# Plan and order of the first mixer's projections: whole-width modulation items, a shared start, and the outer product after the loop

## The chip, the cores and the metric

One core of one Trainium2 chip. The metric is the device time of one execution in microseconds (us). TensorE is called PE in the rows, its weight loads PEld, VectorE DVE, ScalarE ACT, GpSimd POOL and SyncE (which only issues DMAs) SP.

## The reference

A two-layer block on 512 latent and 256 context tokens of width D = 1024, in float32. What concerns the change is the first half of layer 0, cut to its core:

```python
mod_lat = jnp.split((silu(c) @ w_ada[l] + b_ada[l]), 6, axis=-1)      # and mod_ctx from c_ctx
h = modulate(rmsnorm(x, g_mix[0]), mod[0], mod[1])
u = h @ w_in                                   # 1024 -> 3072: value | gate | pool
a = u[..., :1024] * sigmoid(u[..., 1024:2048])
a = silu(layernorm(dwconv(a, w_dw, b_dw, taps=31)))
p = (centred_mean(u[..., 2048:]) - u[..., 2048:]) @ w_pool + b_pool
y = concat([a, p * pool_scale]) @ w_out        # 2048 -> 1024
```

After it come layer 0's mixture of experts, the mLSTM mixer of layer 1, and layer 1's experts. The vectors `mod` have 6 parts of 1024 for each of 2 layers. Those of parts 0 and 1 of layer 0 are made at the very start; the other ten are made in pieces later.

## The kernel before, in words

The kernel is written by hand for each engine: one instruction stream for each, tied by semaphores. An engine carries out its stream in order, so whatever stands behind a wait waits too.

**Stage.** The change lies in the stage from about 45 us to 309 us. All 768 tokens stand as columns, and 1024 channels are 8 blocks of 128 partitions (KD = 8). The start makes the modulated tokens `hTx` from `hT` (`modulated` on ScalarE for block 3, `modulated_x0` on VectorE for the other seven), their rounded part `aTh` (`tokens_high`, ScalarE) and the remainder `aTl = hTx - aTh` (`tokens_low`, VectorE). Weights are split in the same way: `abh` by ScalarE (`unit_high`), `abl` by GpSimd (`low(u)`). A product of float32 quality is then three products: high by high, high weights by low tokens, and low weights by high tokens.

**Units.** There are 24 units (value, gate, pool for each of 8 channel blocks: `V0 G0 P0` to `V7 G7 P7`), each 48 matmuls on TensorE (8 blocks, 2 column cuts of 512 and 256, 3 products), by the function `unit`. After gate i, ScalarE takes the sigmoid, and VectorE multiplies it with the value (`gated_rows(i)`, which stands inside the convolution of block i-1, at its tap 25) and runs the 31-tap convolution of block i (27 taps on VectorE and 4 on ScalarE and GpSimd; 31 on VectorE in the last block). After pool unit i, ScalarE evicts, and GpSimd makes the windowed means. `p0` to `p7` are the products with `w_pool`, into the same PSUM banks as the pool units, each followed by an eviction on ScalarE.

**Items.** `s0` to `s11` are items of the modulation vectors: 8 blocks deep and 256 columns wide, from one buffer of 1 MB (`item_at(n)` is the same place for n < 12), 4 items to a vector. The stationary operand is `scT[:, k, :]`, 2 columns wide, so each product fills only 2 output partitions. SyncE loads item i+1 when item i's matmuls are done (`sp.wait_ge(u_mm, i + 1)`, L487). The item's function is `mods(n)`. Before, an item's 256 columns are cut in four of 64, and the four go to the output partitions 0, 32, 64 and 96.

**Order.** The list `AB_ORDER` gives TensorE's order, and ScalarE and SyncE walk the same list. An entry behind a pool unit or a `p` waits on TensorE until that one is evicted. Two other places use matmuls of this narrow form. At the kernel's start, `spread` sends four 512-column products to the four partition groups, and then

```python
for r in range(8):
    bias(ps[32 * (r // 2):32 * (r // 2) + 2, 0, UW * (r % 2):UW * (r % 2) + UW], r)
```

sends eight 256-column products, two in a row to each group.

**End of the stage.** TensorE sums the convolution's blocks 0 to 3 over the channels (`group_sums`, needs no late work), then blocks 4 to 7 (needs the convolution's end), and the layer norm follows. `pooled_half(1, ...)` is the second half of the output product `@ w_out`, its blocks 8 to 11 standing between `p4` and `p7`, one behind each.

Of the kernel before, what the change touches and what calls it, by code (L numbers as in the profile page):

```python
# [23 lines left out]
F32 = mybir.dt.float32  # L24
F32R = mybir.dt.float32r
I32 = mybir.dt.int32
ALU = mybir.AluOpType
# [3 lines left out]
P = 128  # L31
D = 1024
KD = D // P
# [51 lines left out]
C_SEL = 600  # L85
# [48 lines left out]
def program(nc, x, c, ctx_in, c_ctx, w_ada, b_ada, g_mix, g_ffn, g_final, w_in_ab, w_dw_a, b_dw_a, ln_g_a, ln_b_a,  # L134
# [15 lines left out]
    with es:  # L150
# [235 lines left out]

            return ps[32 * c:32 * c + 2, VBANK[w], VCOL[w]:VCOL[w] + UW]

        def quarter_ps(j, q):

            return ps[32 * q:32 * q + 2, VBANK[0], VCOL[0] + UQ * j:VCOL[0] + UQ * j + UQ]

        vstage = [at(o, UW) for o in (42448, 42704, 42960, 43120, 36976, 37232, 29696, 49520, 48256, 50432)]

        A_XM, A_XC = 6144, 6144 + KE * XM
# [347 lines left out]
        def _(pool):  # L743
# [5 lines left out]
            n = 0  # L749
# [13 lines left out]
                assert n == POOL_LOW[u]  # L763

            low(0)
            pool.wait_ge(md_v, MD_V_END)
            low(1)
            low(2)
            pool.wait_ge(rc_in, 16)
# [244 lines left out]
        def _(pe):  # L1014
# [58 lines left out]
            def mods(n):  # L1073

                pe.wait_ge(u_in[I_SEM[n]], arrived(n))
                src = item_at(n)
                w, j = n // 4, n % 4
                l, r = VECTORS[w]
                if n == 12:
                    pe.wait_ge(x_new, tiles_of(1)[-1][1] + 1 - NT)  # L1080
                if n == 24:
                    pe.wait_ge(u_ev, 5)
                if n == 32:
                    pe.wait_ge(aA, 4 * 14 + 1)
                if n == 36:
                    pe.wait_ge(x_new, tiles_of(3)[-2][1] + 1 - NT)
                if w < 3:
                    row = C_SEL + 2 * ((6 * l + r) * 4 + j)
                    for k in range(KD):
                        for q in range(4):  # L1090
                            mm(quarter_ps(j, q), scT[:, k, :], src[:, k, UQ * q:UQ * q + UQ], k == 0, False)
                    for q in range(4):
                        ins = mm(quarter_ps(j, q), cst[:, row:row + 2], bada[:, UQ * q:UQ * q + UQ], False, True)
                    ins.then_inc(u_mm, 1)
                    return
                for i in range(2):
# [330 lines left out]
            def weight_rests(u, start, last):  # L1427

                pe.wait_ge(pool_s, POOL_LOW[u])
                for k in range(KD):  # L1430
                    for o, toks in halves(start):
                        ins = mm(o, abl[u % SLOTS][:, k, :], aTh[:, k, toks], False, last and k == KD - 1)
                return ins

            def unit(u, start):

                s = u % SLOTS
                pe.wait_ge(ab_act, high_done(u))
                for k in range(KD):
                    if u == 0:  # L1440
                        pe.wait_ge(md_a, MD_A["h", k])
                    for o, toks in halves(start):
                        mm(o, abh[s][:, k, :], aTh[:, k, toks], k == 0, False)
                if u == 0:
                    weight_rests(u, start, False)
                for k in range(KD):
                    if u == 0:
                        pe.wait_ge(md_v, MD_V["l", k])
                    for o, toks in halves(start):
                        ins = mm(o, abh[s][:, k, :], aTl[:, k, toks], False, u == 0 and k == KD - 1)  # L1450
                if u:
                    ins = weight_rests(u, start, True)
                ins.then_inc(ab_use, 1)

            def mixed(k, t):
                return catT[:, k, t * P:(t + 1) * P]

            for kind, i, before in AB_ORDER:
                if kind in ("value", "gate"):
                    if kind == "value" and i:  # L1460
                        pe.wait_ge(glu_done, i)
                    unit(3 * i + UNIT[kind], 2560 + S * UNIT[kind])
                    continue
                if before:
                    pe.wait_ge({"pool": bp_rdy, "pooled": p_rdy}[before[0]], before[1] + 1)
                if kind == "mods":
                    mods(i)
                if kind == "pool":
                    unit(3 * i + UNIT[kind], 0)
                if kind == "pooled":  # L1470
                    g, q = i // 2, i % 2
                    if i == 0:
                        pe.wait_ge(wp_in, 16)
                    pe.wait_ge(pool_s, POOL_DONE[2 * g + 1])
                    for k in range(2):
                        for o, toks in halves(0):
                            ins = mm(o, wpool[:, 2 * g + k, q * P:(q + 1) * P], pooled[(2 * g + k) % 4][:, toks], k == 0, k == 1)
                    ins.then_inc(pg_mm, 1)
                    if i == 4:
                        pe.wait_ge(glu_done, KD)  # L1480
                        pe.wait_ge(p_rdy, 4)
                        for half in range(2):
                            pe.wait_ge(wo_in[half], 16)
                    if i >= 4:
                        pooled_half(1, mixed, wo_at, KD + i - 4, KD + i - 3)

            pe.wait_ge(p_rdy, KD)
            for half in range(2):
                pe.wait_ge(wo_in[2 + half], 16)
# [198 lines left out]
        def _(act):  # L1688
# [14 lines left out]
            def vector_store(w):  # L1703

                act.wait_ge(u_ev, w + 1)
                l, r = VECTORS[w]
                for o in range(2):
                    dst, src = mods_d[l, o, r * D:(r + 1) * D].rearrange("(c n) -> c n", n=UW), vstage[w][o::32, :]
                    if w < 3:
                        dst = mods_d[l, o, r * D:(r + 1) * D].rearrange("(j q n) -> q j n", q=4, n=UQ)  # L1710
                        src = src.rearrange("q (j n) -> q j n", n=UQ)
                    act.dma_start(dst, src).then_inc(u_st[ST_OF[w]], 16)

            def norm(n, t, j):

# [258 lines left out]
            act.wait_ge(md_v, 2)  # L1974
            act.wait_ge(ht_rdy, NT)
            modulated(3)
            for k in range(KD):
                tokens_high(k)
            unit_high(1)
            unit_high(2)  # L1980
# [4 lines left out]
            for kind, i, _ in AB_ORDER:  # L1985
# [9 lines left out]
                    unit_high(3 * i + 4)  # L1995
                if kind == "pool":
                    act.wait_ge(ab_use, 3 * i + 3)
                    if vector is not None:
                        vector_out(vector)
                    if i >= 2:  # L2000
                        act.wait_ge(pool_s, POOL_DONE[i - 2])
                    rows = psf[:, 0:S].rearrange("p (r w) -> p r w", w=GRID_W)
                    go(bpad[i % 2][:, :, PH:PH + GRID_W], rows[:, 0:CROWS], ACT.Copy)
                    go(bpad[i % 2][:, 0:CROWS - 1, PH + GRID_W:PW], rows[:, 1:CROWS, 0:PH], ACT.Copy)
                    go(bpad[i % 2][:, 1:CROWS, 0:PH], rows[:, 0:CROWS - 1, GRID_W - PH:GRID_W], ACT.Copy)
                    go(lpad[i % 2][:, PH:PH + LROWS], rows[:, CROWS:], ACT.Copy).then_inc(bp_rdy, 1)
                    unit_high(3 * i + 5)
                    if vector is not None:
                        vector_store(vector)
                        vector = None  # L2010
                    if i < KD - 1:
                        side_products(i)
                if kind == "pooled":
# [172 lines left out]
        def _(v):  # L2186
# [62 lines left out]
                v.wait_ge(md_a, MD_A["h", k])  # L2249
                v.tensor_tensor(aTl[:, k, :], hTx[:, k, :], aTh[:, k, :].bitcast(F32), ALU.subtract).then_inc(md_v, 1)  # L2250

            for k in (0, 1, 2, 4, 5, 6, 7):
                modulated_x0(k)
            for k in range(KD):
                tokens_low(k)

            def chain(nn):
                ch = CH[nn]
# [709 lines left out]

AR = 51152
UW = 256  # L2970
UQ = 64
# [16 lines left out]
SLOTS = 4  # L2988
# [1 line left out]
UNIT = {"value": 0, "gate": 1, "pool": 2}  # L2990
SIDE = 4
NEXT_ROWS = 25
MD_V = {("m", k): 3 + i for i, k in enumerate((0, 1, 2, 4, 5, 6, 7))}
MD_V.update({("l", k): 10 + k for k in range(KD)})
MD_A = {("m", 3): 1, **{("h", k): 2 + k for k in range(KD)}}
MD_V_END, MD_A_END = 9 + KD, 1 + KD
CV_OPS = 6
V_BANKS = (0, 1, 7, 4, 5, 2, 3)
Q_BANKS = (4, 5, 0, 1, 2, 3)
# [15 lines left out]

R_G, R_F, R_A, R_X, R_M = 1, 2, 10, 15, 16
A_FL = 4
POOL_LOW, POOL_DONE, POOL_SIDE, POOL_TOTAL = {0: 1, 1: 2, 2: 3}, [], [], []
_n = 3
for _p in range(KD):  # L3020
    if _p + 1 < KD:
        POOL_LOW[3 * _p + 3], POOL_LOW[3 * _p + 4] = _n + 1, _n + 2
# [12 lines left out]


AB_ORDER, _last = [], None
for _step in ("V0 G0 P0 V1 G1 s0 P1 V2 G2 s1 P2 V3 s2 p0 G3 s3 P3 V4 s4 p1 G4 s5 P4 V5 s6 p2 G5 s7 P5 V6 s8 p3 G6 s9 P6 V7 G7 "
              "s10 P7 s11 p4 p5 p6 p7").split():
    _kind = {"V": "value", "G": "gate", "P": "pool", "p": "pooled", "s": "mods"}[_step[0]]  # L3040
    AB_ORDER.append((_kind, int(_step[1:]), _last))
    if _kind in ("pool", "pooled"):
# [27 lines left out]
```

## Time and profile before

| | |
|---|---|
| time, median of 3 runs | 2419.34 us (2417.91 to 2419.51) |
| the profiled execution's own time | 2419.51 us |
| its span, first to last instruction | 2417.9 us |
| mean granted TensorE clock | 0.973 |
| TensorE busy | 2273.6 us (94%) |
| VectorE busy | 1588.6 us (66%) |
| ScalarE busy | 994.7 us (41%) |
| GpSimd busy | 473.0 us (20%) |

The profile is of one execution. A row of its timeline has the start, the length, the engine, the line, the operation, output <- inputs, shape and count; in brackets the idle time before it and what ended it. A float32 matmul has two records and two weight loads in the trace. A granted clock of 1.00 is 2.4 GHz, of 0.50 it is 1.2 GHz.

### The profile page before, as it was taken

What the parts mean: (1) busy time and instruction counts of PE and PEld (TensorE: products, weight loads), DVE (VectorE), ACT (ScalarE), POOL (GpSimd) and SP (SyncE); (2) the same over time, 40 slices, a digit from 0 to 9 for tenths busy, and PEclk for the clock granted to TensorE, in tenths of its full rate; (3) what the DMA queues carried; (4) which work ended last, traced back from release to release, by engine and by line L of the source; (5) the groups of instructions that cost most, each with busy time, mean ns of one, the idle gap of its engine ahead of it and who ended that gap; (6) DMA issues with size and microseconds to landing.
All of it is one profiled execution on the core that took longest, in us unless ns stands there. A gap on an engine that the chain in (4) does not pass through costs nothing.

```text
span 2417.9 us, 44948 instructions
## 1 busy us (share of the span) xinstructions
PE 2273.6 (94%) x17419; PEld 1591.4 (66%) x17420; DVE 1588.6 (66%) x1991; ACT 994.7 (41%) x1221; POOL 473.0 (20%) x513
## 2 busy tenths in 40 slices
PE   5999989999999999999969999999999899999984
PEld 3888635457888888888838877666545455555542
DVE  4899955467988898898865742677435543354444
ACT  4222241136777777777652232466322111111111
POOL 1777512200000000000110002111000222233332
PEclk9999999999999999999979999999998999999997
DMA  7333548269999999999961133112624989999997
GB/s 263 101 123 123 184 116 284 97 267 420 422 415 381 398 383 386 385 394 372 363 255 71 70 122 113 51 62 83 249 91 192 405 333 375 405 420 420 420 420 308
DMA packets 178243, 649.28 MB, mean 269 GB/s; under 512 B 28250, under 2 KB 71906, under 8 KB 123370
## 3 DMA queue, kind: packets, MB, share of 16 engines
q1 hardware_dynamic: 150752, 578.45, 61.2%
q0 software_dynamic: 16192, 57.53, 6.6%
q10 hardware_dynamic: 11210, 12.07, 1.4%
q8 instruction: 61, 1.00, 0.2%
q14 instruction: 28, 0.23, 0.0%
HBM read 595.13 MB, written 52.86 MB: 268 GB/s over the span
## 4 chain that ended last, share of the span: by engine, by line
PE 71%; DVE 11%; DMA 11%; ACT 3%; issue 3%; SPq 1%; POOL 0%; DVEq 0%; ACTq 0%; POOLq 0%
PE ps L1016 67%; DMA arena<-in_w_dram 4%; DVE ps L2650 3%; DVE arena L2725 2%; DMA xs_d<-arena 2%; DVE arena L2515 1%; DMA chunk<-in_w_ada_dram 1%; DMA craw<-in_w_in_c_dram 1%; ACT arena L1690 1%; PE ps L1265 1%; DMA arena<-h_d,uix 1%; DVE cwl L2669 1%; PE ps L1243 1%; PE ps L1249 1%; DMA wx<-in_w_dram 1%
## 5 line engine op out<-in xcount | busy, mean ns | idle before, releaser
L1016 PE MATMUL ps<-arena 128*32 128x256 f32 (+4 forms) x9528 | 937.8, 400 | 33.2 <-DVE arena L2515 10.9
L1016 PEld LDWEIGHTS ps<-arena 128*32 128x32 f32 (+1 forms) x9528 | 505.8, 124 | 410.2 <-issue 214.4
L2568 DVE TENSOR_TENSOR wl<-wx,wh 128x2048 fp32r<-128x2048 f32 x228 | 511.3, 2285 | 24.8 <-ACT wh L1690 24.8
L1690 ACT ACTIVATE arena<-ps 128x256 f32<-128x256 f32 (+5 forms) x389 | 176.2, 478 | 816.6 <-PE ps L1016 575.4
L1690 ACT ACTIVATE wh<-wx 128x2048 fp32r<-128x2048 f32 x228 | 432.5, 1915 | 85.8 <-PE ps L1016 73.2
L2515 DVE COPY arena<-arena 128x2048 f32<-128x2048 f32 x180 | 221.0, 1289 | 270.2 <-PE ps L1016 220.7
L1016 PE MATMUL ps<-wh,xT 128*128 128x512 f32 x1184 | 380.4, 395 | 5.0 <-DVE xT L2574 3.7
L1016 PEld LDWEIGHTS ps<-wh,xT 128*128 128x128 f32 x1184 | 223.3, 189 | 57.4 <-DVE xT L2574 4.1
L1016 PE MATMUL ps<-wl,xT 128*128 128x512 f32 x608 | 240.0, 395 | 0.0
L1016 PE MATMUL ps<-wh,gT 128*128 128x512 f32 x608 | 199.5, 399 | 0.0
L2650 DVE SCALAR_TENSOR_TENSOR ps<-arena,par,ps 128x768 f32<-128x768 f32 x196 | 182.5, 1014 | 0.0
L1690 ACT ACTIVATE arena<-arena 128x1024 f32<-128x1024 f32 (+3 forms) x53 | 50.1, 946 | 273.3 <-DVE arena L2276 152.3
L1016 PEld LDWEIGHTS ps<-wl,xT 128*128 128x128 f32 x608 | 114.7, 189 | 24.8
L1016 PEld LDWEIGHTS ps<-wh,gT 128*128 128x128 f32 x608 | 114.5, 188 | 24.8
L953 POOL DMA_DIRECT2D buf_d<-arena x18 | 9.6, 532 | 605.4 <-ACT arena L1690 605.4
L1016 PE MATMUL ps<-wl,gT 128*128 128x512 f32 x304 | 119.4, 393 | 0.0
L851 POOL TENSOR_TENSOR arena<-cst,arena 128x128 f32<-128x128 f32 x96 | 45.4, 514 | 297.3 <-PE ps L1016 230.1
L2669 DVE TENSOR_TENSOR cwl<-craw,cwh 128x512 fp32r<-128x512 f32 (+1 forms) x47 | 38.6, 859 | 81.4 <-ACT cwh L1690 81.4
L1690 ACT ACT_TABLE_LOAD x66 | 84.7, 1283 | 5.1 <-issue 2.9
L1016 PE MATMUL ps<-hTh,cwh 128*128 128x512 f32 x240 | 81.4, 339 | 0.0
L915 POOL TENSOR_TENSOR arena<-arena 128x256 f32<-128x256 f32 x39 | 35.0, 897 | 236.9 <-ACT arena L1690 236.9
L1016 PE MATMUL ps<-hTh,cwl 128*128 128x512 f32 x240 | 80.7, 336 | 0.0
(377 smaller groups left out, 2835.5 us busy)
## 6 DMA issues: line engine op xcount, KB each, us to landing
wx<-in_w_dram SPq DMA_DIRECT2D x228, 1024.0 KB, 8.2
arena<-in_w_dram SPq DMA_DIRECT2D x192, 1024.0 KB, 20.8
arena<-in_w_ada_dram SPq DMA_DIRECT2D x40, 1024.0 KB, 7.8
craw<-in_w_in_c_dram SPq DMA_DIRECT2D x8, 2048.0 KB, 9.2
buf_d<-arena POOLq DMA_DIRECT2D x1, 14848.0 KB, 56.5
arena<-in_w_in_ab_dram SPq DMA_DIRECT2D x24, 512.0 KB, 3.8
arena<-buf_d POOLq DMA_DIRECT2D x19, 512.0 KB, 10.7
buf_d<-arena POOLq DMA_DIRECT2D x19, 512.0 KB, 8.0
```

Source lines behind the costliest of these rows:

```text
L851: return pool.tensor_tensor(dst.rearrange("p (g o) -> p g o", o=4), bc(cst[:, C_G4:C_G4 + 32], 2, 4), bc(raw[:, m, t], 1, 32), ALU.mult)
L915: pool.tensor_tensor(ugg, us0, ugg, ALU.mult).then_inc(un["g"], 1)
L1016: return pe.matmul(bank_ap, lhsT, rhs, start=first, stop=last)
L1243: ins = pe.transpose(ps[:, 4 + k // 4, (k % 4) * P:(k % 4 + 1) * P], pairs(xg)[:, k // 2, k % 2, :], ident)
L1249: ins = pe.transpose(ps[:, q, k * P:(k + 1) * P], pairs(gg)[:, 2 * q + k // 2, k % 2, :], ident)
L1265: ins = pe.transpose(ps[:, bank, i * P:(i + 1) * P], src.rearrange("t (p i) -> t i p", i=2)[:, i, :], ident)
L1690: return act.activation(out_, in_, f, **kw)
L2515: v.tensor_copy(un_w[g], un_raw[g]).then_inc(un["copied"], 1)
L2568: v.tensor_tensor(wl[:, g], wx[:, g], whs[g % NH].bitcast(F32), ALU.subtract).then_inc(m["low"], 1)
L2650: ins = v.scalar_tensor_tensor(acc[k % 2] if k < taps - 1 else total, src, w, acc[k % 2], ALU.mult, ALU.add)
L2669: v.tensor_tensor(cwl[what], craw[what], cwh[what].bitcast(F32), ALU.subtract).then_inc(c_low, 1)
L2725: ins = v.scalar_tensor_tensor(xc[:, ct, :], src, par2[:, ct, k:k + 1], xc[:, ct, :], ALU.mult, ALU.add)
```

## The change

It has five parts.

1. **Items whole.** An item is no longer cut into quarters: for each of the 8 blocks, and for the bias, one matmul of 256 columns goes to partition group j (item j of its vector). ScalarE's store has the plain layout again.
2. **Order.** Items stand later in the list: 8 of them instead of 10 ahead of `G7`'s end, and `s9`, `s10` and `s11` stand between `P7` and `p6`. ScalarE evicts a finished vector only at a `p`.
3. **Outer product after the loop.** The four blocks of `pooled_half` leave the places behind `p4` to `p7` and follow in one piece behind `p7`.
4. **Start shared.** `modulated` of block 6 moves from VectorE to ScalarE, behind the `tokens_high` of blocks 0 to 3; `tokens_low` of the odd blocks moves from VectorE to GpSimd, between `low(0)` and `low(1)`. VectorE now alternates modulation and remainder.
5. **Unit 0's products.** Their order becomes that of the other units: high by high, high by low tokens, low weights.

```diff
@@ gpsimd
             low(0)
-            pool.wait_ge(md_v, MD_V_END)
+            for k in range(1, KD, 2):
+                n += 1
+                pool.wait_ge(md_a, MD_A["h", k])
+                pool.tensor_tensor(aTl[:, k, :], hTx[:, k, :], aTh[:, k, :].bitcast(F32), ALU.subtract).then_inc(pool_s, 1)
+                assert n == POOL_HT[k]
             low(1)
             low(2)
@@ tensor, mods(n)
                 if w < 3:
-                    row = C_SEL + 2 * ((6 * l + r) * 4 + j)
                     for k in range(KD):
-                        for q in range(4):
-                            mm(quarter_ps(j, q), scT[:, k, :], src[:, k, UQ * q:UQ * q + UQ], k == 0, False)
-                    for q in range(4):
-                        ins = mm(quarter_ps(j, q), cst[:, row:row + 2], bada[:, UQ * q:UQ * q + UQ], False, True)
-                    ins.then_inc(u_mm, 1)
+                        mm(vector_ps(w, j), scT[:, k, :], src[:, k, :], k == 0, False)
+                    mm(vector_ps(w, j), cst[:, C_SEL + 2 * ((6 * l + r) * 4 + j):C_SEL + 2 * ((6 * l + r) * 4 + j) + 2], bada[:], False, True
+                       ).then_inc(u_mm, 1)
                     return
@@ tensor, unit(u, start)
-                if u == 0:
-                    weight_rests(u, start, False)
                 for k in range(KD):
-                    if u == 0:
+                    if u == 0 and k % 2 == 0:
                         pe.wait_ge(md_v, MD_V["l", k])
+                    if u == 0 and k % 2:
+                        pe.wait_ge(pool_s, POOL_HT[k])
                     for o, toks in halves(start):
-                        ins = mm(o, abh[s][:, k, :], aTl[:, k, toks], False, u == 0 and k == KD - 1)
-                if u:
-                    ins = weight_rests(u, start, True)
+                        mm(o, abh[s][:, k, :], aTl[:, k, toks], False, False)
+                pe.wait_ge(pool_s, POOL_LOW[u])
+                for k in range(KD):
+                    for o, toks in halves(start):
+                        ins = mm(o, abl[s][:, k, :], aTh[:, k, toks], False, k == KD - 1)
                 ins.then_inc(ab_use, 1)
@@ tensor, the loop over AB_ORDER
-                    if i == 4:
-                        pe.wait_ge(glu_done, KD)
-                        pe.wait_ge(p_rdy, 4)
-                        for half in range(2):
-                            pe.wait_ge(wo_in[half], 16)
-                    if i >= 4:
-                        pooled_half(1, mixed, wo_at, KD + i - 4, KD + i - 3)
+            pe.wait_ge(glu_done, KD)
+            pe.wait_ge(p_rdy, 4)
+            for half in range(2):
+                pe.wait_ge(wo_in[half], 16)
+            pooled_half(1, mixed, wo_at, KD, KD + 4)
@@ scalar
             modulated(3)
-            for k in range(KD):
+            for k in range(4):
+                tokens_high(k)
+            modulated(6)
+            for k in range(4, KD):
                 tokens_high(k)
@@ scalar, at a pool unit
-                    if vector is not None:
-                        vector_out(vector)
...
-                    if vector is not None:
-                        vector_store(vector)
-                        vector = None
@@ vector
-            for k in (0, 1, 2, 4, 5, 6, 7):
+            for k in (0, 1, 2):
                 modulated_x0(k)
-            for k in range(KD):
-                tokens_low(k)
+            tokens_low(0)
+            modulated_x0(4)
+            tokens_low(2)
+            modulated_x0(5)
+            tokens_low(4)
+            modulated_x0(7)
+            tokens_low(6)
@@ AB_ORDER
-for _step in ("V0 G0 P0 V1 G1 s0 P1 V2 G2 s1 P2 V3 s2 p0 G3 s3 P3 V4 s4 p1 G4 s5 P4 V5 s6 p2 G5 s7 P5 V6 s8 p3 G6 s9 P6 V7 G7 "
-              "s10 P7 s11 p4 p5 p6 p7").split():
+for _step in ("V0 G0 P0 V1 G1 P1 V2 G2 s0 P2 V3 s1 p0 G3 s2 P3 V4 s3 p1 G4 s4 P4 V5 s5 p2 G5 s6 P5 V6 s7 p3 G6 P6 V7 G7 "
+              "s8 P7 s9 p4 s10 p5 s11 p6 p7").split():
```

## Rows read from the trace of the kernel before

**Rows 1.** Chain that ended last, 52 to 500 us: start, length, engine, line

```profile
52.94 158.72 PE ps L1016 x1330
...
243.79 0.96 DVE arena L2621
...
274.76 0.87 DVE arena L2621
...
308.82 44.41 PE ps L1016 x136
```

**Rows 2.** Timeline of TensorE, 266 to 318 us

```profile
268.97 1.07 PE L1016 MATMUL ps<-arena,scT 128*2 128x64 f32 x64
...
270.08 3.10 PE L1016 MATMUL ps<-aTh,abh 128*128 128x512 f32 x16
273.02 2.98 PE L1016 MATMUL ps<-aTl,abh 128*128 128x512 f32 x16
275.84 2.99 PE L1016 MATMUL ps<-aTh,abl 128*128 128x512 f32 x16
279.96 1.08 PE L1016 MATMUL ps<-arena,scT 128*2 128x64 f32 x64 [1.13 <-ACT arena L1690]
...
281.08 17.45 PE L1016 MATMUL ps<-arena 128*128 128x512 f32 x48
298.46 1.50 PE L1016 MATMUL ps<-arena,ones 128*32 128x512 f32 x16
308.82 2.79 PE L1016 MATMUL ps<-arena,ones 128*32 128x512 f32 x16 [8.86 <-DVE arena L2653]
...
314.94 1.45 PE L1016 MATMUL ps<-arena,onesd 128*128 128x512 f32 x4
```

**Rows 3.** Timeline of the weight loads of eight 256-column products at the kernel's start

```profile
11.76 0.15 PEld L1016 LDWEIGHTS ps<-bada,cst 128*2 128x2 f32 x4 [0.28 <-issue]
12.18 0.15 PEld L1016 LDWEIGHTS ps<-bada,cst 128*2 128x2 f32 x4 [0.28 <-issue]
```

**Rows 4.** Items' loads issued in 85 to 300 us: time from issue to landing

```profile
DMA to landing us min/median/max: 6.7/7.6/8.2
```

**Rows 5.** Stretches at the stage's end: busy time by engine, PEclk, DMA share, GB/s

```profile
304.00:305.00 1.00, 0.00 (x0) 0.00 (x0) 1.00 (x2) 0.00 (x0) 0.00 (x0) 0.76 0.00 0
...
314.00:315.00 1.00, 1.00 (x3) 0.39 (x2) 0.00 (x0) 0.00 (x0) 0.00 (x0) 0.62 0.90 266
```

**Rows 6.** Timeline of the stage's start, 40 to 110 us, all engines

```profile
45.71 1.30 ACT L1690 ACTIVATE hTx<-arena,mB,mA 128x256 f32<-128x256 f32 x2 [2.72 <-DVE mB L2236]
45.71 5.55 DVE L2243 TENSOR_SCALAR hTx<-arena,mA,mB 128x256 f32<-128x256 f32 x14
46.92 5.96 ACT L1690 ACTIVATE aTh<-hTx 128x768 fp32r<-128x768 f32 x8
...
51.17 7.03 DVE L2250 TENSOR_TENSOR aTl<-hTx,aTh 128x768 fp32r<-128x768 f32 x8
...
59.05 2.99 PE L1016 MATMUL ps<-aTh,abh 128*128 128x256 f32 x16
```

**Rows 7.** Timeline, GpSimd and VectorE at once: 140 to 200 and 357 to 392 us

```profile
152.24 2.40 POOL L762 TENSOR_TENSOR abl<-arena,abh 128x1024 fp32r<-128x1024 f32 x1 [1.46 <-ACT abh L1690]
152.31 2.37 DVE L2625 COPY arena<-arena 128x45 f32<-128x45 f32 x1
...
358.35 5.99 POOL L851 TENSOR_TENSOR arena<-cst,arena 128x128 f32<-128x128 f32 x11
358.94 3.10 DVE L2309 SCALAR_TENSOR_TENSOR arena<-arena,rs 128x1024 f32<-128x1024 f32 x1
...
387.78 1.31 DVE L2309 SCALAR_TENSOR_TENSOR arena<-arena,rs 128x1024 f32<-128x1024 f32 x1
```

**Rows 8.** Groups by form, 52 to 310 us: GpSimd on 768 columns

```profile
L787 POOL TENSOR_TENSOR arena<-arena 128x768 f32<-128x768 f32 x7 | 12.9, 1841 | 27.1 <-DVE arena L2653 27.1
```

**Rows 9.** Timeline of ScalarE, 266 to 300 us

```profile
284.24 0.99 ACT L1690 ACTIVATE arena<-ps,pscb,par 128x768 f32<-128x768 f32 x1
```

More of the change, by code:

```diff
@@ L387, in vector_ps @@
             return ps[32 * c:32 * c + 2, VBANK[w], VCOL[w]:VCOL[w] + UW]
-        def quarter_ps(j, q):
-            return ps[32 * q:32 * q + 2, VBANK[0], VCOL[0] + UQ * j:VCOL[0] + UQ * j + UQ]
         vstage = [at(o, UW) for o in (42448, 42704, 42960, 43120, 36976, 37232, 29696, 49520, 48256, 50432)]
@@ L1425, in halves @@
                 return (psf[:, start:start + cut], slice(0, cut)), (psf[:, start + cut:start + S], slice(cut, S))
-            def weight_rests(u, start, last):
-                pe.wait_ge(pool_s, POOL_LOW[u])
-                for k in range(KD):
-                    for o, toks in halves(start):
-                        ins = mm(o, abl[u % SLOTS][:, k, :], aTh[:, k, toks], False, last and k == KD - 1)
-                return ins
             def unit(u, start):
@@ L1443, in unit @@
                         mm(o, abh[s][:, k, :], aTh[:, k, toks], k == 0, False)
-                if u == 0:
-                    weight_rests(u, start, False)
                 for k in range(KD):
-                    if u == 0:
+                    if u == 0 and k % 2 == 0:
                         pe.wait_ge(md_v, MD_V["l", k])
+                    if u == 0 and k % 2:
+                        pe.wait_ge(pool_s, POOL_HT[k])
                     for o, toks in halves(start):
-                        ins = mm(o, abh[s][:, k, :], aTl[:, k, toks], False, u == 0 and k == KD - 1)
-                if u:
-                    ins = weight_rests(u, start, True)
+                        mm(o, abh[s][:, k, :], aTl[:, k, toks], False, False)
[3 more added lines that the diff above has]
+                        ins = mm(o, abl[s][:, k, :], aTh[:, k, toks], False, k == KD - 1)
                 ins.then_inc(ab_use, 1)
-            def mixed(k, t):
-                return catT[:, k, t * P:(t + 1) * P]
             for kind, i, before in AB_ORDER:
@@ L1478, in _, with mixed @@
                     ins.then_inc(pg_mm, 1)
-                    if i == 4:
-                        pe.wait_ge(glu_done, KD)
-                        pe.wait_ge(p_rdy, 4)
-                        for half in range(2):
-                            pe.wait_ge(wo_in[half], 16)
-                    if i >= 4:
-                        pooled_half(1, mixed, wo_at, KD + i - 4, KD + i - 3)
+            def mixed(k, t):
+                return catT[:, k, t * P:(t + 1) * P]
+            pe.wait_ge(glu_done, KD)
[3 more added lines that the diff above has]
+            pooled_half(1, mixed, wo_at, KD, KD + 4)
             pe.wait_ge(p_rdy, KD)
@@ L1707, in vector_store @@
                 for o in range(2):
[L1708 to L1712, printed above, removed]
+                    act.dma_start(mods_d[l, o, r * D:(r + 1) * D].rearrange("(c n) -> c n", n=UW),
+                                  vstage[w][o::32, :]).then_inc(u_st[ST_OF[w]], 16)
             def norm(n, t, j):
@@ L2250, in tokens_low @@
                 v.tensor_tensor(aTl[:, k, :], hTx[:, k, :], aTh[:, k, :].bitcast(F32), ALU.subtract).then_inc(md_v, 1)
-            for k in (0, 1, 2, 4, 5, 6, 7):
+            for k in (0, 1, 2):
                 modulated_x0(k)
-            for k in range(KD):
-                tokens_low(k)
+            tokens_low(0)
[5 more added lines that the diff above has]
+            tokens_low(6)
             def chain(nn):
@@ L2970 @@
 UW = 256
-UQ = 64
 VECTORS = ((0, 2), (0, 3), (0, 4), (0, 5), (1, 0), (1, 1), (1, 3), (1, 2), (1, 4), (1, 5))
@@ L2992 @@
 NEXT_ROWS = 25
[L2993 to L2996, printed above, removed]
+MD_V = {("m", 0): 3, ("m", 1): 4, ("m", 2): 5, ("l", 0): 6, ("m", 4): 7, ("l", 2): 8, ("m", 5): 9, ("l", 4): 10, ("m", 7): 11, ("l", 6): 12}
+MD_A = {("m", 3): 1, ("h", 0): 2, ("h", 1): 3, ("h", 2): 4, ("h", 3): 5, ("m", 6): 6, ("h", 4): 7, ("h", 5): 8, ("h", 6): 9, ("h", 7): 10}
+MD_V_END, MD_A_END = 12, 10
 CV_OPS = 6
@@ L3017 @@
 A_FL = 4
-POOL_LOW, POOL_DONE, POOL_SIDE, POOL_TOTAL = {0: 1, 1: 2, 2: 3}, [], [], []
-_n = 3
+POOL_LOW, POOL_HT, POOL_DONE, POOL_SIDE, POOL_TOTAL = {0: 1, 1: 6, 2: 7}, {1: 2, 3: 3, 5: 4, 7: 5}, [], [], []
+_n = 7
 for _p in range(KD):
```

## The prediction, on record before the changed kernel ran

> **What bounds the kernel now.** I read first the chain that ended last [rows 1]. From 52.9 us on it is TensorE without a break for 159 us; from there to 308.8 us it is mostly VectorE with the convolution; then TensorE again, from the second channel sum on, up to the first token tile of the output product at 353 us. So in this stage two engines are nearly level, and the reader is to see that neither has slack to give: what makes TensorE longer by a few us per channel block is paid at once in the first half, and in the second half as soon as it overtakes the convolution.
>
> Second, TensorE's timeline at the end of the stage [rows 2]. One narrow item stands at 268.97 and the last at 279.96; behind it come `p4` to `p7` with the four blocks of the output product (281.08 to 298.46), then the channel sum of blocks 0 to 3, and then TensorE stands idle for 8.9 us until the convolution ends. That idle time is the only slack on TensorE. The third view, the granted clock [rows 5], says what it costs: the clock falls to half in the idle time (4.5 us after the last matmul) and is back only at 314.6, so that the work from 308.82 to 314.94 runs at half speed.
>
> **Items whole: the main term.** Before, an item costs the path 1.23 us: from 268.97 to 273.02 there are 4.05 us, of which one third of a unit (2.82, from 273.02 to 275.84) is not the item's [rows 2]. It has 8 x 4 + 4 products of 64 columns. A float32 product takes about 1.7 ns per column: between 281.08 and 298.46 there are 10,240 columns in 17.38 us [rows 2], which makes 0.43 us for 256. One after another the 36 products would take 3.9 us, so that the four partition groups do run side by side. After the change all nine products of an item go to one group. What that does is seen at the kernel's start [rows 3]: eight 256-column products, two in a row to each group, step on by two products in 0.42 us, that is, the second one of a group waits for the first (all four groups at once would step by four). So an item becomes 9 x 0.43 + 0.1 of entry = 3.98 us, +2.75. The bounds are 3.8 (0.42 each, no entry) and 4.15 (0.25 more of entry). There are twelve items, and all twelve stand ahead of the point at which the chain goes on: 12 x 2.75 = **+33.0** (30.8 to 35). That the store on ScalarE gets a plainer layout costs nothing and gives nothing; nobody waits for it before the next stage's loads.
>
> **Start shared.** Before, unit 0 ends at 59.05 [rows 6]. ScalarE gets one modulation more: 1.2 us from 45.71 to 46.92. If nothing else changed, its last rounding would end at 54.2, the two remaining thirds of unit 0 would follow, 0.35 + 2 x 2.82, and unit 0 would end at 60.2: +1.1, the lower bound. But GpSimd now works beside VectorE. The row of a 45-column copy of VectorE that takes 2.37 us, just as long as GpSimd's 2.40 beside it, and the one of a two-input operation of 1024 columns that takes 3.10 us beside GpSimd and 1.31 alone [rows 7], say that such pairs run one after the other. (The Trainium skill, "SBUF — State Buffer", section "Who interferes with whom", has it as a rule: a two-port VectorE operation, or one with two inputs in SBUF against a GpSimd operation that reads SBUF, blocks the other fully. By it the sum is that of the next sentence, without it the +1.1.) From 48.1, when VectorE has done three modulations (six of the 0.40 us instructions from 45.71), there remain three modulations (0.8 each), four remainders on VectorE (0.88 each) [rows 6] and four on GpSimd (1.84 each [rows 8]): 13.3 us in a row, the last at 61.4; then the last pair of products 0.35 and the third with low weights 2.82, which makes 64.6. I take **+5.5**. If the gaps hold TensorE's clock down for the last third as well, 1.4 more: upper bound 7. Behind GpSimd's remainders stand `low(1)` and `low(2)`; the first is ready at about 64, and unit 1 wants it only in its last third, at 70. Unit 0's new order costs nothing by itself but makes the remainders due one third earlier, which is in these numbers.
>
> **Order at the end.** After `P7` comes `s9`, `p4`, `s10`, `p5`, `s11`. The items share one buffer, so SyncE issues the load of `s10` when `s9` is done (0.15 us later), and it lands 6.7 to 8.2 us after that [rows 4]; nothing else fills the queue there, I take 7.3. `p4` covers 2.6 of these 7.45 us, so TensorE is idle for 4.85, and the same once more ahead of `s11`. Before, item 11 had the whole of `P7` to arrive. 2 x 4.85 = **+9.7** (8.5 to 11.5). The outer product's eight matmuls no longer fill the eviction between `p6` and `p7`: that turn takes 4.2 us (281.08 to the eviction's end, 284.24 + 0.99 [rows 2, 9]) instead of 2.6: **+1.6**. The evictions behind `p4` and `p5` lie under the load waits, and if these were gone would cost 1.1 each.
>
> **What is given back.** TensorE's idle time ahead of 308.82 takes up **-9.1** (from 299.7, when the first channel sum's streaming is done). TensorE now comes to the second channel sum out of 8 us of unbroken work, so the clock is full: the stretch from 308.82 to 314.94 needs 1.3 for the sum and 1.7 for two products of 512 columns, 3.0 instead of 6.1: **-3.1**. Against that, the two idle times of 4.85 us are just longer than the 4.5 after which the clock fell before [rows 5]. If it falls, it stays down for some 5.8 us of work, and an item loses 2.9. At 4.85 against 4.5 I count one of the two: **+2.9** (0 to 5.8).
>
> **The sum.** 33.0 + 5.5 + 9.7 + 1.6 - 9.1 - 3.1 + 2.9 = +40.5 us, to the profiled execution's own time of 2419.5 (the median of the runs is 2419.3): **2460 us**. Check against VectorE: gate 7 would end at 268.97 + 5.5 + (8 x 3.98 - 10 x 1.23) = 294; gate 6 is at VectorE at about 270, the interval of two gated products is 31.0 when VectorE alone sets it (243.79 to 274.76 [rows 1]), so the last is at 301 and the convolution ends 34 us later, at 335. TensorE comes to the second channel sum at 352. So TensorE sets the end with 17 us to spare, and the idle time moves to VectorE. All that follows hangs on this point by semaphores, down to the experts; the loads that stood behind item 11 in SyncE's queue (four pieces of `w_out`, 1 MB each) are wanted 25 us later and are there by then.
>
> **Rivals.**
> - *The load waits are not there* (the single buffer's load lands under other work, or SyncE is ahead). Then -9.7, -2.9, and +2.2 for the evictions: 2449.6. For it speaks only that loads of this kind never held TensorE up in the loop before; against it that the next item's load can't start before the last one's matmuls end.
> - *The whole item costs no more than the quarters* (a product with a stationary operand 2 columns wide is set by something other than its columns). The 33.0 go. What remains is 7.5, or 4.6 without the clock's fall: 2424, not slower by what can be measured. It decides from an item price of 1.25 us downwards; each 0.1 us above costs 1.2 us in all. Against it stands the step of 0.42 us [rows 3].
> - *The start does not block and the clock stays up*: 40.5 - 4.4 - 2.9: 2452.7. It is inside my forecast's own range.
> - *VectorE sets the end after all*, at 335 instead of 352: it would need 17 us less on TensorE, that is, the first two rivals in good part; the time would be some 23 us above before, 2443.
>
> **How the numbers follow.** The forecast (items at full price, load waits at the end) has 0.80; no load waits 0.06; VectorE sets the end 0.03; items at the old price 0.04; something dearer that I don't see, such as both falls of the clock with slow loads, 2470 and more, 0.05; something cheaper, 0.02. The range of 2449 to 2470 takes in the bounds of start (-4.4, +1.5), items (-2.2, +2), loads (-1.2, +1.8) and clock (-2.9, +2.9), not all at their ends together, and the first rival. A difference under 0.2% (4.8 us) can't be told from none: faster 0.02, within 0.04, slower 0.94.
>
> **What would show it.** Of the changed kernel's trace I expect: items with 16 records of 128x256 in place of 64 of 128x64, some 3.4 us for them and 0.43 for the bias; the first unit's end at 64 to 65 us, with VectorE's modulations or remainders stretched beside GpSimd's; TensorE waiting for a DMA of `w_ada` ahead of `s10` and of `s11`, for 4 to 5 us each; no idle time of TensorE ahead of the second channel sum, which stands at about 352, with VectorE idle since 335; and the granted clock at 1.00 there. I am wrong if the items last under 3 us, if the chain between 52 and 350 us still passes through the convolution, or if the stages behind 350 us change by more than 2 us in length.

## The result, and the profile after

The changed kernel takes 2457.96 us (median of 4 runs, 2453.40 to 2463.05) against 2418.62 us before: 1.0166 times as long, 95% interval 1.0139 to 1.0194, or +39.3 us. The profiled execution took 2465.1 us, a little more than any timed one; its trace is read up to the output product, and what lies behind it is spoken of below.

The chain that ended last, 40 to 430 us of the changed kernel: start, length, engine and line.

```profile
50.37 3.79 DVE hTx L2227 x2
...
59.89 251.00 PE ps L1016 x1332
...
316.08 5.10 DMA arena<-in_w_ada_dram
...
321.31 5.75 PE ps L1016 x18
327.07 5.15 DMA arena<-in_w_ada_dram
...
342.16 52.47 PE ps L1016 x176
...
394.75 1.24 DVE arena L2264
```

Against [rows 1] the convolution is gone from the chain. TensorE runs through from unit 0 to `P7`, then two loads of items stand in it, then TensorE again up to the first tile of the output product, which VectorE takes up at 394.75 instead of 353.36, as the chain of the kernel before has it: +41.4 us.

```profile
353.36 1.24 DVE arena L2275
```

TensorE's timeline from 270 to 380 us says where (brackets: idle time before the row):

```profile
298.15 3.61 PE L1016 MATMUL ps<-arena,scT 128*2 128x256 f32 x16
301.60 0.59 PE L1016 MATMUL ps<-bada,cst 128*2 128x256 f32 x2
...
305.06 2.98 PE L1016 MATMUL ps<-aTl,abh 128*128 128x512 f32 x16
...
312.00 3.62 PE L1016 MATMUL ps<-arena,scT 128*2 128x256 f32 x16 [1.13 <-ACT arena L1679]
...
315.98 2.85 PE L1016 MATMUL ps<-arena 128*128 128x512 f32 x8
321.31 5.30 PE L1016 MATMUL ps<-arena,scT 128*2 128x256 f32 x16 [2.49 <-DMA arena<-in_w_ada_dram]
...
326.97 2.85 PE L1016 MATMUL ps<-arena 128*128 128x512 f32 x8
332.36 5.24 PE L1016 MATMUL ps<-arena,scT 128*2 128x256 f32 x16 [2.54 <-DMA arena<-in_w_ada_dram]
...
337.95 2.85 PE L1016 MATMUL ps<-arena 128*128 128x512 f32 x8
342.16 9.71 PE L1016 MATMUL ps<-arena 128*128 128x512 f32 x24 [1.36 <-ACT arena L1679]
351.80 2.79 PE L1016 MATMUL ps<-arena,ones 128*32 128x512 f32 x32
...
356.34 1.45 PE L1016 MATMUL ps<-arena,onesd 128*128 128x512 f32 x4
```

An item now has 16 records of 256 columns and costs 4.09 us (298.15 to 305.06 less 2.82, as worked out for [rows 2]) instead of 1.23; both prices are read at one item. Ahead of `s10` and `s11` TensorE waits 2.5 us for a DMA. Both channel sums stand in one row (351.80, 32 records), with no idle time between. VectorE is done with the convolution at 337.8 and then waits:

```profile
336.83 0.95 DVE L2642 TENSOR_TENSOR arena<-arena,ps 128x768 f32<-128x768 f32 x1
357.83 2.68 DVE L2645 TENSOR_TENSOR arena<-arena,ps 128x768 f32<-128x768 f32 x3 [20.05 <-PE ps L1016]
```

The items' loads from issue to landing, first the eight issued in 85 to 300 us, then the three behind 300 us:

```profile
DMA to landing us min/median/max: 5.2/5.3/5.4
...
DMA to landing us min/median/max: 5.1/5.1/5.2
```

The granted clock in stretches of 2 us, at the start and at the two waits (columns: stretch, length, busy time and instructions of PE, PEld, DVE, ACT and POOL, then the granted clock, the DMA share and GB/s):

```profile
52.00:54.00 2.00, 0.38 (x2) 0.00 (x0) 2.00 (x2) 0.51 (x1) 1.87 (x2) 0.91 0.13 44
54.00:56.00 2.00, 0.61 (x2) 0.30 (x2) 2.00 (x5) 1.00 (x2) 0.00 (x0) 0.94 0.00 0
...
58.00:60.00 2.00, 0.59 (x3) 0.12 (x1) 1.82 (x2) 1.01 (x2) 0.76 (x2) 0.50 0.00 0
...
64.00:66.00 2.00, 2.00 (x8) 1.71 (x8) 0.00 (x0) 0.00 (x0) 2.00 (x2) 0.50 0.00 0
...
322.00:324.00 2.00, 2.00 (x6) 0.56 (x5) 2.00 (x4) 0.00 (x0) 0.00 (x0) 0.50 0.00 0
...
332.00:334.00 2.00, 1.65 (x4) 0.50 (x5) 2.00 (x4) 0.00 (x0) 0.00 (x0) 0.56 0.00 0
```

And the start, 44 to 70 us, all engines, against [rows 6]:

```profile
47.08 1.30 ACT L1679 ACTIVATE hTx<-arena,mB,mA 128x256 f32<-128x256 f32 x2 [2.97 <-DVE mB L2220]
...
49.93 3.94 POOL L765 TENSOR_TENSOR aTl<-hTx,aTh 128x768 fp32r<-128x768 f32 x2 [3.39 <-ACT aTh L1679]
50.29 3.87 DVE L2227 TENSOR_SCALAR hTx<-arena,mA,mB 128x256 f32<-128x256 f32 x2
...
59.89 1.00 PE L1016 MATMUL ps<-aTh,abh 128*128 128x512 f32 x2 [1.41 <-ACT aTh L1679]
60.69 5.32 PE L1016 MATMUL ps<-aTl,abh 128*128 128x512 f32 x16
65.81 3.10 PE L1016 MATMUL ps<-aTh,abl 128*128 128x512 f32 x16
68.74 2.95 PE L1016 MATMUL ps<-aTh,abh 128*128 128x256 f32 x16
```

VectorE's two instructions for block 4 take 3.87 us instead of 0.8, as long as GpSimd's two remainders beside them, and ScalarE and TensorE wait for them. Unit 0 ends 21.7 us after the start's first modulation (68.74 less 47.08) instead of 13.3: +8.3. What TensorE waits for last is not a remainder but ScalarE's last rounding: the pair of products behind it starts 12.8 us after the first modulation (59.89) instead of 7.2 (52.94 less 45.71, [rows 1, 6]), which is 5.6 of the 8.3. The other 2.7 lie behind it, in the second third, which takes 5.12 us at half clock. The three other traces with this start have unit 0's end at 20.5 to 21.2 us.

### The profile page after: what moved, and what is told of

Its sections match the earlier page's. It is cut to its first block, busy times and chain, and to the rows that moved or that the text cites. A ratio compares the mean times of both kernels' runs of the same rounds, so it can differ in the third digit from the quotient of the medians.

```text
span 2463.5 us, 43653 instructions
## 1 busy us (share of the span) xinstructions
PE 2323.2 (94%) x16771; PEld 1604.0 (65%) x16772; DVE 1588.3 (64%) x1985; ACT 996.7 (40%) x1223; POOL 481.4 (20%) x517
## 4 chain that ended last, share of the span: by engine, by line
PE 81%; DMA 9%; DVE 4%; issue 2%; ACT 2%; SPq 1%; POOL 0%; DVEq 0%; ACTq 0%; POOLq 0%
PE ps L1016 77%; DMA arena<-in_w_dram 4%; DMA xs_d<-arena 2%; DMA chunk<-in_w_ada_dram 1%; PE ps L1262 1%; DVE arena L2504 1%; ACT arena L1679 1%; PE ps L1240 1%; PE ps L1246 1%; DMA wx<-in_w_dram 1%; PE ps L1109 0%; DMA arena<-in_w_ada_dram 0%; DVE hTx L2227 0%; DMA buf_d<-arena 0%; SPq L584 0%
## 5 line engine op out<-in xcount | busy, mean ns | idle before, releaser
L1016 PE MATMUL ps<-arena,scT 128*2 128x256 f32 x640 | 79.2, 418 | 11.8 <-DMA arena<-in_w_ada_dram 10.7
L1016 PE MATMUL ps<-aTh,abh 128*128 128x512 f32 (+1 forms) x384 | 76.2, 351 | 7.7 <-ACT aTh L1679 7.7
```

The lines of the kernel that those rows point to most:

```text
L1016: return pe.matmul(bank_ap, lhsT, rhs, start=first, stop=last)
```

## The experiments

Eleven kernels, and one of them twice. "Shift" is the start of VectorE's first row on the output product (before: 353.36 us) in the run's trace, against the kernel before; the time is the median with its interval as a ratio to the kernel before on the same chip.

| kernel | time, us | before, us | ratio, 95% interval | shift |
|---|---|---|---|---|
| changed kernel | 2457.96 | 2418.62 | 1.0166 (1.0139 to 1.0194) | +41.4 |
| items whole alone | 2440.78 | 2417.87 | 1.0100 (1.0083 to 1.0117) | +22.1 |
| order and outer product alone | 2418.18 | 2417.87 | 0.9996 (0.9985 to 1.0008) | -3.3 |
| start alone | 2425.06 | 2417.87 | 1.0028 (1.0015 to 1.0040) | +4.9 |
| changed, items in quarters | 2424.66 | 2417.87 | 1.0023 (1.0011 to 1.0034) | +4.9 |
| changed, old start | 2449.54 | 2420.04 | 1.0131 (1.0101 to 1.0161) | +30.9 |
| changed, VectorE makes all remainders | 2455.52 | 2420.04 | 1.0143 (1.0112 to 1.0173) | +33.8 |
| items in halves | 2428.55 | 2420.04 | 1.0040 (1.0026 to 1.0055) | +2.1 |
| outer product alone | 2416.84 | 2420.04 | 0.9994 (0.9980 to 1.0007) | -1.7 |
| unit 0's order alone | 2422.11 | 2417.88 | 1.0013 (1.0002 to 1.0024) | +0.9 |
| changed, p5 ahead of s10 | 2453.82 | 2417.88 | 1.0139 (1.0118 to 1.0160) | +36.3 |
| outer product held back | 2416.47 | 2417.88 | 0.9991 (0.9977 to 1.0004) | -4.4 |
| the same again | 2417.42 | 2418.28 | 0.9996 (0.9983 to 1.0009) | -4.3 |

### One part at a time

**Items whole alone**: part 1 of the diff on the kernel before.

> The kernel before with part 1 alone: items whole, everything else as it was. Theory (products to one partition group go one after another): an item costs 3.98 us instead of 1.23, so TensorE finishes the channel sum of blocks 0 to 3 near 299.7 + 12 x 2.75 = 333 us, level with the convolution (gate 7 at 296.5, VectorE at 299, plus 34: 333). The idle time and the half clock ahead of the second sum go: +21 us. Rival (the item costs as before, the time came from the order and the start): 0.

Measured +22.9 us, in the trace +22.1. TensorE's timeline has both channel sums in one row:

```profile
332.49 2.79 PE L1012 MATMUL ps<-arena,ones 128*32 128x512 f32 x32
```

No idle time between the two sums, as expected. The items are the main term, and in this kernel TensorE's idle time of 8.9 us and the clock take a third of it back.

**Order and outer product alone**: parts 2 and 3.

> The kernel before with parts 2 and 3 alone: the new order and the outer product in one piece, items still in quarters. Theory: two load waits of about 2.5 us and the longer turn fit into TensorE's 8.9 us of idle time; the second sum starts at 307 to 309 us and runs at full clock, which gives about 3 us: -3 to -5 us, faster than before. Rival (the order itself costs, by its load waits): +5 us.

```profile
284.57 1.89 PE L1016 MATMUL ps<-arena,scT 128*2 128x64 f32 x64 [4.21 <-DMA arena<-in_w_ada_dram]
...
292.13 1.07 PE L1016 MATMUL ps<-arena,scT 128*2 128x64 f32 x64 [2.19 <-DMA arena<-in_w_ada_dram]
...
307.10 2.79 PE L1016 MATMUL ps<-arena,ones 128*32 128x512 f32 x32
```

The trace has the forecast stretch: both load waits are there (4.2 and 2.2 us, where I had put 2.5 for each), the sums are closed up at 307.10, and the output product starts 3.3 us earlier. The time does not show it: the interval reaches from -3.6 to +1.9 us. That the new order costs nothing that can be measured by itself stands; that it gains is not shown.

**Start alone**: parts 4 and 5, with the old order.

> The kernel before with parts 4 and 5 alone: the shared start and unit 0's order. Theory: unit 0 ends 8 us later, as in the changed kernel (modulations of VectorE held up by GpSimd's remainders, and half clock in unit 0), and since both TensorE and VectorE wait for it, all of it reaches the end: +8 us. Rival (the convolution's slack takes it up): 0 to +3 us.

The time is +7.2 us (3.6 to 9.7), the one trace has +4.9 at the output product. The theory's 8 lies inside, the rival's 0 to 3 does not. But against the theory, not all of it reaches the end: in the trace unit 0 ends 7.8 us later, the second channel sum starts 5.3 later (314.16 us), and TensorE's idle time ahead of it is 6.7 us instead of 8.9.

**The changed kernel with items in quarters**: part 1 taken back.

> The changed kernel with part 1 taken back: items in quarters, new order and new start. Theory: the 33 us of the items go, and with them most of the change: +4 to +6 us against the kernel before (start +8, order -3). Rival (the items are not the main term): +30 us or more.

Measured +6.8 us (2.7 to 8.2), a little above the 4 to 6 that I expected. The load of `s10` takes longer here than in the changed kernel at the same place, and TensorE waits 4.3 us for it:

```profile
285.47 6.88 DMA arena<-in_w_ada_dram
```

With the other parts in place the items are worth 39.3 - 6.8 = 32.5 us, without them 22.9. The parts alone add up to 22.9 + 0.3 + 7.2 = 30.4, all together 39.3 (by the shifts 23.7 and 41.4). I put the difference down to the slack that each part alone may use, and all together only once: TensorE's idle time ahead of the second channel sum and the slow stretch behind it, 12 us in sum.

### The start

**The changed kernel with the old start**: parts 4 and 5 taken back.

> The changed kernel with parts 4 and 5 taken back: whole items, new order, old start. Theory: the start's delay goes through to the end undiminished where TensorE alone sets the end: 8 to 9 us less than the changed kernel, +30 to +33 us against the kernel before. Rival (as with quartered items, part of the start's delay is taken up by slack): only 5 us less, +36.

+29.5 us (24 to 39), 10 less than the changed kernel, in the trace 10.5 less. Of these, 8.3 are the start; some 1.7 is one fall of the clock at `s10` or `s11`, which this trace has once and the changed kernel's twice, and 0.6 lies ahead of the stage. So in the trace, where TensorE alone sets the end, the start is paid in full, against the rival; the times by themselves don't settle it, as their interval holds the rival's +36 too.

**All remainders on VectorE**: the changed kernel with

```diff
@@ gpsimd
-            for k in range(1, KD, 2):
...
-                pool.tensor_tensor(aTl[:, k, :], hTx[:, k, :], aTh[:, k, :].bitcast(F32), ALU.subtract).then_inc(pool_s, 1)
+            pool.wait_ge(md_v, MD_V_END)
@@ vector
...
```

VectorE makes all eight remainders (l) between its modulations (m), in the order m0 m1 m2 l0 l1 m4 l2 l3 m5 l4 m7 l5 l6 l7.

> The changed kernel with the four odd remainders done by VectorE instead of GpSimd; ScalarE still does the modulation of block 6. Theory (GpSimd's operations hold up VectorE's): without them the modulations come on time, ScalarE's last rounding ends near 54 us, the last remainder near 58.5, and unit 0 ends 2.5 us later than before instead of 8.3: 5 to 6 us less than the changed kernel. Rival (the delay comes from ScalarE's extra modulation and unit 0's order): no less than in the changed kernel.

```profile
45.39 1.31 ACT L1673 ACTIVATE hTx<-arena,mB,mA 128x256 f32<-128x256 f32 x2 [2.72 <-DVE mB L2214]
...
49.47 0.87 DVE L2221 TENSOR_SCALAR hTx<-arena,mA,mB 128x256 f32<-128x256 f32 x2
...
53.78 2.65 PE L1012 MATMUL ps<-aTh,abh 128*128 128x512 f32 x6 [1.16 <-ACT aTh L1673]
56.24 3.92 PE L1012 MATMUL ps<-aTl,abh 128*128 128x512 f32 x16
...
62.83 1.56 PE L1012 MATMUL ps<-aTh,abh 128*128 128x256 f32 x8
```

The time is +35.5 us (27 to 42), 4 less than the changed kernel; the trace has 7.6 less, of which 1.7 lies ahead of the stage and some 1.7 is one fall of the clock fewer at the items. The modulation of block 4 is back at 0.87 us. Unit 0 ends 17.4 us after the first modulation, 4.2 us sooner than in the changed kernel's trace and 3.0 to 3.7 sooner than in the three others with its start: that is GpSimd's part, against the rival. But 4.1 us against before remain, not 2.5. They are again a wait for ScalarE's roundings (53.78), since VectorE's modulations now stand between its remainders, and a second third that takes 3.75 us.

**Unit 0's order alone**: on the kernel before, the third with low weights goes last (`ins = weight_rests(u, start, True)` behind the remainders' third for unit 0 too).

> The kernel before with unit 0's new order alone (part 5): the third with low weights stands last, the remainders are due one third earlier; who makes them is as before. Theory: the last remainder is ready at 58.2 us as before, so the second third ends at 58.6 and the unit at 61.4: +2.4 us at the unit's end, and with the slack behind it 0 to +2.4 at the end. Together with the 4.2 us of GpSimd this leaves 1.7 of the 8.3 for ScalarE's modulation and the clock. Rival (the order is free): unit 0 ends at 59 us.

```profile
58.42 0.88 PE L1016 MATMUL ps<-aTl,abh 128*128 128x512 f32 x2 [0.25 <-DVE aTl L2247]
59.10 4.29 PE L1016 MATMUL ps<-aTh,abl 128*128 128x512 f32 x16
63.23 0.99 PE L1016 MATMUL ps<-aTh,abh 128*128 128x256 f32 x5
```

The last remainder comes as expected, but the last third takes 4.13 us instead of 2.83, since part of it runs at 1.2 GHz, and the unit ends 4.0 us late instead of 2.4. The time is +4.2 us (0.5 to 5.8), where I had expected 0 to 2.4; the trace has +0.9 at the output product. The 4.0 are about what was left over in the kernel before this one, 4.1, but they are not the same wait: here TensorE waits for the last remainder (58.42), there for the roundings. So the run does not show how the 4.1 divide into VectorE's alternation, ScalarE's extra modulation and unit 0's order, and no run here does.

### The item's price and the load waits

**Items in halves**: on the kernel before,

```diff
-            return ps[32 * q:32 * q + 2, VBANK[0], VCOL[0] + UQ * j:VCOL[0] + UQ * j + UQ]
+            g, s = (2 * j + q) % 4, (2 * j + q) // 4
+            return ps[32 * g:32 * g + 2, VBANK[0], VCOL[0] + UH * s:VCOL[0] + UH * s + UH]
...
-                        for q in range(4):
+                        for q in range(2):
```

with UH = 128, and the store's layout to match.

> The kernel before with items in two halves of 128 columns, in two partition groups. Theory (time goes by the columns that one group gets in a row): an item costs 9 x 0.215 + 0.1 = 2.0 us, half of the whole one; +0.8 us for each of 12 items, of which TensorE's idle time takes up a part, so that VectorE's convolution ends 5 us later: +3 to +6 us. Rival (any cut with fewer than four groups costs the full price): item 4 us, +21.

```profile
278.13 1.92 PE L1017 MATMUL ps<-arena,scT 128*2 128x128 f32 x32
279.88 0.39 PE L1017 MATMUL ps<-bada,cst 128*2 128x128 f32 x4
```

In the kernel before, the bias of the item at 268.97 [rows 2] follows at

```profile
269.86 0.29 PE L1016 MATMUL ps<-bada,cst 128*2 128x64 f32 x8
```

From an item's first product to the bias it is 0.89 us in quarters, 1.75 in halves and 3.45 whole: 1 to 2 to 4, by the columns that one group gets in a row. The price is settled. The time is not what I expected: +8.5 us (6.3 to 13.3) against 3 to 6, while the one trace has only +2.1 at the output product. The profiled execution was the fastest of the ten (2421.20 us), and in it the clock stayed up in TensorE's wait of 2.8 us ahead of the second sum. So the trace is not that of a usual execution, and where the others lose their time stays open.

**p5 ahead of s10** in the changed kernel: `s9 p4 p5 s10 p6 s11 p7`.

> The changed kernel with p5 moved ahead of s10 (s8 P7 s9 p4 p5 s10 p6 s11 p7). Theory: the load of s10 (5.1 us) then lies under p4, an eviction and p5; one load wait of 2.5 us and one fall of the clock (1.7 us) go, the turn between p4 and p5 costs 1.3 of it back: 2 to 3 us less than the changed kernel at the output product. Rival (the wait is not that of the load): unchanged.

```profile
323.70 3.62 PE L1016 MATMUL ps<-arena,scT 128*2 128x256 f32 x16 [1.08 <-ACT arena L1679]
...
333.12 3.61 PE L1016 MATMUL ps<-arena,scT 128*2 128x256 f32 x16 [2.59 <-DMA arena<-in_w_ada_dram]
```

One load wait is gone, the other stays, and neither item runs at half clock: 5.1 us less at the output product, some 3 as expected and the rest from the second fall that did not come either. The medians differ by 4 us (1.0139 against 1.0166, with overlapping intervals).

### The clock in the idle time

**Outer product alone**: part 3 on the kernel before.

> The kernel before with part 3 alone: the outer product's four blocks in one piece behind p7. Theory: TensorE ends the first channel sum at 304.5 instead of 300 us, the idle time shrinks to 4.3 us, the clock does not fall or falls late, and the work behind it gains up to 3 us; the convolution still ends at 308.8: -1 to -3 us. Rival (the clock falls whatever the length of this idle time): 0.

```profile
308.50 2.79 PE L1016 MATMUL ps<-arena,ones 128*32 128x512 f32 x16 [4.60 <-DVE arena L2654]
```

The idle time is 4.6 us, the second sum still runs slowly (2.79 us of busy time against 1.50 at full clock), and the clock falls at about 308.2 us, 4.3 us after the last matmul and just ahead of the sum. It is back some 3 us after the sum's start instead of some 6: -1.7 us in the trace, nothing in the time that can be told from none.

**Outer product held back**: as above, with `pe.wait_ge(conv_s, conv_end(KD - 1) - 10)` ahead of `pooled_half(1, ...)`.

> The kernel before with the outer product's four blocks in one piece behind p7 and held back until the convolution has ten steps left. Theory (the clock falls after some 4.5 us without matmuls): TensorE's idle time is split in one of about 4 us and one of about 2, the clock stays at full rate ahead of the second channel sum, and the layer norm's first stretch gains 3 us; the convolution's end stays: -3 us at the output product. Rival (the fall is not tied to this idle time): 0, the clock half as before.

```profile
298.03 7.11 PE L1016 MATMUL ps<-arena 128*128 128x512 f32 x16 [1.35 <-DVE ps L2652]
305.07 1.50 PE L1016 MATMUL ps<-arena,ones 128*32 128x512 f32 x16
307.34 1.50 PE L1016 MATMUL ps<-arena,ones 128*32 128x512 f32 x16 [0.77 <-DVE arena L2655]
...
310.58 1.45 PE L1016 MATMUL ps<-arena,onesd 128*128 128x512 f32 x4
```

The second sum runs at full clock, and from it to the closing product (307.34 to 310.58) it is 3.2 us instead of 6.1. That is 2.9 of the trace's 4.4 us. The other 1.5 are an earlier end of the convolution (307.34 against 308.82), which I had not expected and can't explain. The idle times are shorter than I had put them, too: 1.35 and 0.77 us instead of 4 and 2. I ran it again to see whether it beats the kernel before:

> The kernel with the outer product's blocks held back, once more, because its first timing left it open whether it is faster than the kernel before. Theory (the clock stays up in most executions): 3 us faster, 0.999. Rival (other executions lose the clock elsewhere, so the gain of one trace is no gain on the whole): 1.000.

The second trace is like the first: 3.2 us for the stretch, -4.3 us at the output product. But the times give 0.9991 and 0.9996, and both intervals hold 1 as well as the 0.999 of the theory. The gain of the stretch is there in both traces; that the kernel is faster is not shown.

## Why the prediction was right, and where its terms were not

I forecast +40.5 us (2460); measured are +39.3 (2458), inside the range. Term by term, as the trace up to the output product has it:

| term | forecast | measured |
|---|---|---|
| 12 items | +33.0 | 12 x (4.09 - 1.23) = +34.3 |
| start (unit 0) | +5.5 | +8.3 |
| two load waits | +9.7 | 2.49 + 2.54 = +5.0 |
| turn between p6 and p7 | +1.6 | 342.16 - 337.95 - 2.6 = +1.6 |
| idle time used up | -9.1 | -9.1 |
| full clock behind the sum | -3.1 | 356.34 - 351.80 - 1.3 against 6.1 = -2.9 |
| clock falls at the items | +2.9 | 5.66 + 5.59 less 2 x 3.98 = +3.3 |
| ahead of the stage | | 47.08 - 45.71 = +1.4 |
| sum | +40.5 | +41.9, against 41.4 seen |

**Items: right**, in mechanism and size. Quarters, halves and whole items, and the kernel with part 1 taken back, leave the rival (no dearer) nothing. What the run in halves adds is that it goes by the group, not by the number of products. The Trainium skill, "TensorE: Matmul & The Clock Gate", section "Part 3: Packing small matmuls — row/col tiling", says that matmuls at different tile positions run at the same time; here 32 products of 64 columns took 0.89 us over four groups and eight of 256 took 3.45 us in one.

**Start: mis-sized**, and outside the bounds that I gave (1.1 to 7). The forecast summed the two engines' instructions in a row, 13.3 us, up to the last remainder, and put one pair of products and the last third behind it at full rate. The step that failed is this path: the last remainder came 14.7 us after the first modulation, a little sooner than the 15.7 that I had put. But TensorE had waited for the last rounding until 59.89, so that both remaining thirds still stood behind that, and the first of them took 5.12 us instead of 2.83 at half clock. I had put 1.4 us on the clock, in the upper bound only. The blocking itself is right: 3.87 us for two instructions of 0.4, and 2.36 for the last two, together 4.5 more than two pairs of 0.87, near the 4.2 by which unit 0 ends sooner when GpSimd has no part. The Trainium skill, "SBUF — State Buffer", section "Who interferes with whom", calls it an exclusive lock, and the trace agrees: VectorE's pair ends at 54.2 us, when GpSimd's two remainders have ended at 53.9.

**Load waits: half of the forecast.** I wrote that nothing else fills the queue there, and took 7.3 us to landing all the same, from the loads inside the loop [rows 4]. In these traces the time goes with how soon a load is issued behind another one. In the loop of the kernel before it is 1.1 us behind a load of a unit's weights (181.04 and 182.18 us), and 7.6 us to landing. In the changed kernel the longer items themselves make it 4.0 us (185.33 and 189.31), and 5.3. Behind `P7` the load of `s10` comes 5.2 us behind a piece of `w_out` (310.90 and 316.08) and lands in 5.1; in the same place with items in quarters it comes 2.3 us behind (283.13 and 285.47) and takes 6.88. The waits exist and have the cause that I named; `p5` ahead of `s10` takes one away. The first rival (no waits) falls.

**Clock at the items: the size about right, the reasoning wrong.** I set an idle time of 4.85 us against the 4.5 after which the clock had fallen, and counted one fall of 2.9. The waits were only 2.5, the clock fell all the same, at 322.0 us, 0.7 into the item behind the first, and at the end of the second (332.25), and each fall cost 1.65. In other traces of whole items in this order it fell in one of the two, and with the waits spread in neither. Start's 2.8 us too little, loads' 4.7 too much and the items' 1.3 too little nearly cancel; part of the good total is luck.

**VectorE's 17 us to spare: 14.0.** The convolution is out of the chain, as forecast. It ends at 337.8 us (forecast 335), and TensorE comes to the second channel sum at 351.80 (352); up to the layer norm's first row VectorE waits 20.0 us.

**Behind 350 us** the profiled execution grows by another 4.2 us (41.4 to 45.6), more than the 2 that I had named as a sign of error. The other traces' shifts change there too, and both ways: +19.9 from +22.1 with items whole, +27.8 from +30.9 with the old start, +8.3 from +4.9 with the start alone, +37.3 from +33.8 with VectorE's remainders, -7.7 from -4.4 with the outer product held back. I take it for the scatter of one execution, against which 2 us was too fine a sign; that none of the 4.2 comes from the change is not shown.

## What to carry to other kernels

A product with a few output rows costs its columns one after another in its partition group; cutting it over four groups was worth a factor of 3.9 in the products and 3.3 in what an item costs the chain, and where such products stand a dozen times on the chain, that is the first thing to look at. Effects of parts do not add up where the kernel has one piece of slack: the idle time on TensorE took a third of the first part's cost, and nothing of it when the second part had used it. A transfer's time is to be taken from a place with the same neighbours at the same distance, and the change may move them apart. Work moved to an idle GpSimd is not free if it reads SBUF beside a VectorE on the path.

## What was not expected of the hardware

TensorE's granted clock fell to half at waits of 2.5 us behind 2.6 us of matmuls (changed kernel, half from 322.0 to 325.4 and from 332.25 to 335.7 us), though not in each trace. In unit 0 of the changed kernel it was full only from 52.4 to 55.8 us, when the engine mostly waited, busy for 0.38 and 0.61 us of two stretches of 2. Then it fell, and stayed at half until 66.0; in another trace with the same start (the start alone) it was at half all the way to 63.3 us. With the outer product held back, TensorE was busy almost without a break from 298.03 to 306.6 us ahead of a wait of 0.77, the clock stayed at full, and the stretch behind took 3.2 us instead of 6.1.
